# Four-stage transformer kernel on one core: identity products ahead of the stage borders, other PSUM places, waits and VectorE order there

**Profiler page.** One profiled execution on the slowest core, in us unless ns is written; L12 is line 12 of the kernel. 1 busy time (PEld: TensorE's weight loads), 2 busy tenths in 40 slices (PEclk: granted clock), 3 DMA queues, 4 the chain that ended last, 5 costly groups with the idle time before them and its releaser, 6 DMA issues.

```text
span 1110.2 us, 21270 instructions
## 1 busy us (share of the span) xinstructions
PE 1085.6 (98%) x8510; PEld 1019.6 (92%) x8510; DVE 763.3 (69%) x1023; ACT 547.6 (49%) x699; POOL 209.7 (19%) x222
## 2 busy tenths in 40 slices
PE   8999999899989999998999999999999999999997
PEld 8999999798989999997999999999999899999996
DVE  5756665886679877656775898566558557666664
ACT  6435433667666344345684643344443555443343
POOL 0006000031069995000000497000000000000000
PEclk9999999999999999998999999999999999999999
DMA  7765445242346554452334565554434235545531
GB/s 254 288 244 193 171 175 206 97 166 77 120 153 236 220 193 171 176 205 86 127 146 152 215 222 177 202 188 170 170 120 169 95 115 192 206 170 182 202 145 38
DMA packets 34976, 189.63 MB, mean 171 GB/s; under 512 B 3824, under 2 KB 4592, under 8 KB 18544
## 3 DMA queue, kind: packets, MB, share of 16 engines
q1 hardware_dynamic: 32624, 181.48, 45.4%
q10 hardware_dynamic: 2016, 6.43, 1.7%
q0 software_dynamic: 288, 1.05, 0.3%
HBM read 187.90 MB, written 1.05 MB: 170 GB/s over the span
## 4 chain that ended last, share of the span: by engine, by line
PE 90%; DVE 4%; ACT 4%; issue 1%; DMA 0%; SPq 0%; ACTq 0%; DVEq 0%
PE ps L491 43%; PE ps L538 20%; PE ps L569 10%; PE ps L668 5%; PE ps L512 2%; PE ps L591 2%; DVE gu_low L1598 2%; ACT gu_high L1040 1%; PE ps L457 1%; PE ps L619 1%; PE ps L924 1%; PE ps L955 1%; PE ps L650 1%; ACT hT_high L1094 0%; DMA gu_raw<-in_wgu 0%
## 5 line engine op out<-in xcount | busy, mean ns | idle before, releaser
L491 PE MATMUL ps<-hT_high,gu_high 128*128 128x256 f32 x1344 | 380.4, 283 | 1.2 <-DVE gu_low L1598 1.2
L491 PE MATMUL ps<-hT_high,gu_low 128*128 128x256 f32 x1344 | 380.3, 283 | 0.0
L491 PE MATMUL ps<-hT_low,gu_high 128*128 128x256 f32 x1344 | 380.3, 283 | 0.0
L491 PEld LDWEIGHTS ps<-hT_high,gu_high 128*128 128x128 f32 x1344 | 257.6, 192 | 4.8 <-DVE gu_low L1598 1.4
L491 PEld LDWEIGHTS ps<-hT_low,gu_high 128*128 128x128 f32 x1344 | 257.7, 192 | 3.1
L491 PEld LDWEIGHTS ps<-hT_high,gu_low 128*128 128x128 f32 x1344 | 257.7, 192 | 0.0
L1119 ACT ACTIVATE gu_high<-gu_raw 128x2048 fp32r<-128x2048 f32 x86 | 164.8, 1916 | 127.9 <-PE ps L491 126.7
L1706 DVE TENSOR_TENSOR gu_low<-gu_raw,gu_high 128x2048 fp32r<-128x2048 f32 x85 | 199.9, 2352 | 15.8 <-ACT gu_high L1119 15.7
L1690 DVE TENSOR_TENSOR ffn_s<-scratch,ps 128x256 f32<-128x256 f32 x88 | 36.9, 419 | 165.3 <-PE ps L491 165.3
L1111 ACT ACTIVATE ffn_s<-ffn_s 128x256 f32<-128x256 f32 x88 | 36.8, 418 | 215.1 <-DVE ffn_s L1685 215.0
L1127 ACT ACTIVATE dn_high<-dn_raw 128x1024 fp32r<-128x1024 f32 x84 | 88.9, 1058 | 59.3 <-PE ps L538 59.3
(11 more groups left out here) (312 smaller groups left out, 1892.4 us busy)
## 6 DMA issues: line engine op xcount, KB each, us to landing
gu_raw<-in_wgu SPq DMA_DIRECT2D x126, 1024.0 KB, 4.8
dn_raw<-in_wdn SPq DMA_DIRECT2D x88, 512.0 KB, 5.2
x<-in_x SPq DMA_DIRECT2D x2, 512.0 KB, 5.3
gu_raw<-in_wgu SPq DMA_DIRECT2D x2, 512.0 KB, 6.2
scratch<-in_glu ACTq DMA_DIRECT2D x1, 1024.0 KB, 6.6
scratch<-in_biasM ACTq DMA_DIRECT2D x1, 1024.0 KB, 5.4
out_x<-scratch SPq DMA_DIRECT2D x4, 256.0 KB, 2.6
s5in<-in_s5in ACTq DMA_DIRECT2D x1, 768.0 KB, 4.2
```

Of the source, the lines that this page charges most:

```text
L491: i = nc.tensor.matmul(bank(4 + 2 * w + h)[:, 0:SEQ], gu[pw_][:, sl, o:o + P], hT[px][:, k, :], start=(pw_, px, k) == (0, 0, 0), stop=(pw_ ...
```

**Timings so far.**

| what | value |
| --- | --- |
| time, median of 3 runs | 1112.12 us (1110.68 to 1113.28) |
| time of the profiled execution | 1111.99 us |
| span of the profiled execution | 1110.2 us |
| TensorE busy | 1085.6 us (98% of the span) |
| VectorE busy | 763.3 us (69%) |
| ScalarE busy | 547.6 us (49%) |
| TensorE's share of the chain that ended last | 90% |
| mean granted TensorE clock | 0.991 |
| granted clock, 8.00 to 12.15 us (start) | 0.65 |
| granted clock, 204.90 to 209.99 us (start of the first mixing stage) | 0.77 |
| granted clock, 510.40 to 516.20 us (start of the second mixing stage) | 0.65 |
| the ten products of zeros at the start (L714, two records each) | 4.64 us for 20 records |

**Reference program.**

```python
def first_block(x, ...):
    f = _swiglu(_rmsnorm(x, ffn1_pre_g), ffn1_w_gate, ffn1_w_up, ffn1_w_down)
    x = x + 0.5 * _rmsnorm(f, ffn1_post_g)
    h = _rmsnorm(x, mix_pre_g)
    qkv = h @ w_qkv                       # first mixing stage: two kinds of attention
    ...
    x = x + _rmsnorm(heads @ w_out, mix_post_g)
    f = _swiglu(_rmsnorm(x, ffn2_pre_g), ffn2_w_gate, ffn2_w_up, ffn2_w_down)
    return x + 0.5 * _rmsnorm(f, ffn2_post_g)

def second_block(x, ...):
    for layer in range(2):
        h = rms_norm(x, ...)
        x = x + (ab_mixer if layer % 2 == 0 else cd_mixer)(h, ...)
        h = rms_norm(x, ffn_norm[layer])
        x = x + swiglu(h, ffn_w_gate[layer], ffn_w_up[layer], ffn_w_down[layer])
    return rms_norm(x, final_norm)
```

**Modification.**

`fill` puts products of the identity with itself into TensorE's order at three places: seven behind the first transposes of the start, and five and three ahead of the two first transposes at the borders into the first and the second mixing stage. At these two borders a chunk has half a bank for itself in an alternating order (`chunk`), each chunk is waited for alone (`chunk_done`), and all transposes of the second column half move behind the third chunk's products. In the last item of the first two feed-forward stages the split of the coming weight item is made in two halves, the first of which waits for the gate product alone. In `after_ffn` the product of bank 1 with the gain moves behind the first piece of `x`, and two waits for ScalarE's squares go. At the border into the second feed-forward stage the split of the next weights moves between the chunks 0 to 3 and 4 to 7.

```diff
...
         def by_gate(buffer):
             return buffer[:, 0, :].rearrange("p (w n) -> p w n", w=2)
+        def chunk(n, c):
+            return ps[:, 512 * (4 + c % 4) + c // 4 * SEQ:][:, 0:SEQ] if n in (1, 3) else \
+                ps[:, 2048 + c * SEQ:2048 + (c + 1) * SEQ]
+        def chunk_done(n, c):
+            return KC * n + (c if n in (1, 3) else c // 2 * 2 + 1) + 1
         block = ctx.enter_context(nc.Block())
...
                         pe.wait_ge(s["x_loaded%d" % h], 16)
                     elif c % 4 == 0:
                         wait_x(pe, n - 1, 2 * t + h)
-                    at_ = (c % 2) * SEQ + t * P
-                    i = nc.tensor.transpose(bank(4 + c // 2)[:, at_:at_ + P], x[:, t, c * P:(c + 1) * P],
+                    i = nc.tensor.transpose(chunk(n, c)[:, t * P:(t + 1) * P], x[:, t, c * P:(c + 1) * P],
                                             ident[:, :])
-                    if t == 1 and c % 2 == 1:
+                    if t == 1:
                         i.then_inc(s["hT_psum"], 1)
+            def fill(n, b):
+                for _ in range(n):
+                    nc.tensor.matmul(bank(b)[:, SEQ:SEQ + P], ident[:, :], ident[:, :], start=True, stop=True)
             def broadcast_rinv(k, b):
...
                 sl = item % 2
                 pe.wait_ge(s["gu_split"], item + 1)
                 for k in range(KC):
+                    wait_hT(n, k)
                     if k == 3:
                         after_three()
-                    wait_hT(n, k)
                     for h in range(2):
                         for pw_, px in PASSES:
                             wk = gu[pw_][:, sl, k * SEQ:(k + 1) * SEQ]
...
                                                  start=(pw_, px, k) == (0, 0, 0),
                                                  stop=(pw_, px, k) == (1, 0, KC - 1))
                 i.then_inc(s["proj_done"], 1)
+            def rest_of_x(n):
+                transposes(n, 0, 1)
+                transposes(n, 1, 1)
             def rope_transposes(k):
...
             pe.wait_ge(s["ident_loaded"], 16)
             for t in range(TT):
                 transposes(0, t, 0)
-            def rest_of_x(n):
-                transposes(n, 0, 1)
-                transposes(n, 1, 1)
+            fill(7, 1)
             ffn(0, 0, lambda: rest_of_x(0))
+            fill(5, 7)
             transposes(1, 0, 0)
+            fill(3, 7)
             transposes(1, 1, 0)
-            transposes(1, 0, 1)
-            project_first(0, 1, False, lambda: transposes(1, 1, 1))
+            project_first(0, 1, False, lambda: rest_of_x(1))
             for v in range(1, 3):
                 project(0, v, False)
             for k in range(3):
...
             ffn(1, 2, lambda: transposes(2, 1, 1))
+            fill(5, 7)
             transposes(3, 0, 0)
+            fill(3, 7)
             transposes(3, 1, 0)
-            transposes(3, 0, 1)
             def stick_scores(b):
...
                 return (s["rg_done"], k + 1) if k < 4 else (s["sbo_done"], k - 3)
-            project_first(1, 3, True, lambda: transposes(3, 1, 1))
+            project_first(1, 3, True, lambda: rest_of_x(3))
             broadcast_rinv(2, 7)
             for v in range(1, 4):
                 project(1, v, True)
...
             def norm_out(n, chunks=range(KC)):
                 for c in chunks:
-                    act.wait_ge(s["hT_psum"], 4 * n + c // 2 + 1)
-                    nc.scalar.activation(hT[0][:, c, :], bank(4 + c // 2)[:, c % 2 * SEQ:(c % 2 + 1) * SEQ],
-                                         ACT.Copy, scale=col(COL_GAIN + n * KC + c)) \
+                    act.wait_ge(s["hT_psum"], chunk_done(n, c))
+                    nc.scalar.activation(hT[0][:, c, :], chunk(n, c), ACT.Copy, scale=col(COL_GAIN + n * KC + c)) \
                       .then_inc(s["hT_high"], 1)
             def ffn(f, side={}):
...
                     if not late:
                         silu()
-                    if not static or base + i + 2 < N_ITEMS:
+                    if static and i == FCH - 1 and f < 2:
+                        act.wait_ge(gu_loaded[sl], arrived(base + 2))
+                        act.wait_ge(s["gate_ready"], plain(G0 + 1))
+                        nc.scalar.activation(gu[0][:, sl, 0:GU // 2], gu_raw[:, sl, 0:GU // 2], ACT.Copy) \
+                          .then_inc(s["last_half"], 1)
+                        act.wait_ge(s["up_ready"], plain(G0 + 1))
+                        nc.scalar.activation(gu[0][:, sl, GU // 2:], gu_raw[:, sl, GU // 2:], ACT.Copy) \
+                          .then_inc(s["gu_high"], 1)
+                    elif not static or base + i + 2 < N_ITEMS:
                         act.wait_ge(gu_loaded[sl], arrived(base + 2))
                         act.wait_ge(s["up_ready"], plain(G0 + 1))
                         nc.scalar.activation(gu[0][:, sl, :], gu_raw[:, sl, :], ACT.Copy) \
...
             post_mix_square(2)
             post_mix_square(1)
             post_mix_square(3)
-            norm_out(2)
+            norm_out(2, range(4))
             gu_high(FFN_ITEM[1] + 1)
+            norm_out(2, range(4, KC))
             norm(2)
             dn_high_first(1)
...
             def norm_low(n, chunks=range(KC)):
                 for c in chunks:
-                    dve.wait_ge(s["hT_high"], KC * n + c // 2 * 2 + 2)
+                    dve.wait_ge(s["hT_high"], chunk_done(n, c))
                     nc.vector.scalar_tensor_tensor(
-                        hT[1][:, c, :], bank(4 + c // 2)[:, c % 2 * SEQ:(c % 2 + 1) * SEQ],
+                        hT[1][:, c, :], chunk(n, c),
                         col(COL_GAIN + n * KC + c), hT[0][:, c, :], ALU.mult, ALU.subtract) \
                       .then_inc(s["hT_low"], 1)
...
                         row_scale((0, 1, 3, 5)[f], 1)
                     nc.vector.tensor_tensor(sil_s[:, h, :], gate[:, 0:SEQ], rB[:, :], ALU.mult) \
                       .then_inc(s["gate_scaled"], 1)
+                    halves = static and i == FCH - 1 and f < 2
+                    sl = (base + i) % 2
+                    if halves:
+                        dve.wait_ge(s["last_half"], f + 1)
+                        nc.vector.tensor_tensor(gu[1][:, sl, 0:GU // 2], gu_raw[:, sl, 0:GU // 2],
+                                                gu[0][:, sl, 0:GU // 2], ALU.subtract)
                     dve.wait_ge(s["up_ready"], plain(G0 + 1))
                     if not static or G0 + i >= 2:
                         dve.wait_ge(s["act_ready"], plain(G0 - 1))
...
                     dve.wait_ge(s["act_high"], plain(G0 + 1))
                     nc.vector.tensor_tensor(act_s[1][:, h, :], prod_s[:, h, :], act_s[0][:, h, :],
                                             ALU.subtract).then_inc(s["act_ready"], 1)
-                    sl = (base + i) % 2
-                    if not static or (base + i + 2 < N_ITEMS and (f, i) != (2, FCH - 1)):
+                    if halves:
+                        dve.wait_ge(s["gu_high"], plain(base + 3))
+                        nc.vector.tensor_tensor(gu[1][:, sl, GU // 2:], gu_raw[:, sl, GU // 2:],
+                                                gu[0][:, sl, GU // 2:], ALU.subtract).then_inc(s["gu_split"], 1)
+                    elif not static or (base + i + 2 < N_ITEMS and (f, i) != (2, FCH - 1)):
                         dve.wait_ge(s["gu_high"], plain(base + 3))
                         nc.vector.tensor_tensor(gu[1][:, sl, :], gu_raw[:, sl, :], gu[0][:, sl, :],
                                                 ALU.subtract).then_inc(s["gu_split"], 1)
...
                 for k in (0, 2):
                     wait_bank(dve, p, k)
                     gained(p, k)
-                dve.wait_ge(s["psq_done"], 3 * p + 1)
-                gained(p, 1)
                 row_factor(p, 0)
                 normed_x(p, 0)
+                gained(p, 1)
                 row_factor(p, 1)
                 normed_x(p, 2)
                 normed_x(p, 1)
                 norm_low(p + 1, range(2))
-                dve.wait_ge(s["psq_done"], 3 * p + 2)
                 gained(p, 3)
                 norm_low(p + 1, range(2, 3))
                 normed_x(p, 3)
...
             dve.wait_ge(s["psq_done"], 6)
             gained(1, 3)
             normed_x(1, 3)
-            norm_low(2)
-            gu_low(FFN_ITEM[1] + 1)
+            norm_low(2, range(4))
+            dve.wait_ge(s["gu_high"], FFN_ITEM[1] + 2)
+            gu_low_half(FFN_ITEM[1] + 1, 0)
+            norm_low(2, range(4, KC))
+            gu_low_half(FFN_ITEM[1] + 1, 1)
             norm_rows(2)
             next_splits(1)
             ffn(1)
```

(2 more changed lines are left out.)

**Effect.** Change in run time: -0.46%.

The changed kernel takes 1106.11 us (median of 6 runs, 1105.44 to 1107.51), the kernel before, run beside it, 1111.13 us (6 runs, 1109.99 to 1113.28). The ratio is 0.9954, 95% interval 0.9944 to 0.9965: 0.46% faster. The profiled execution took 1105.69 us, with a span of 1103.6 us against 1110.2 us before, so the two spans lie 6.6 us apart where the medians lie 5.0 us apart.

What follows compares the result with a forecast made beforehand. TensorE was taken to bound the kernel, with 98% of the span. Terms of 2.3, 3.0, 0.7 and 1.0 us made 7.0 us, less 1.3 us lost again, leaving 5.7 us: 1106.4 us, range 1103.0 to 1109.8.

Steps and rivals of the forecast that it cites:

- The step on the first product: Borders into the first and second mixing stages: first product starts 1.1 us and 1.2 us earlier.
- The step on the slow products: First 18 products of both mixing stages run at 0.13 us, saving 1.1 and 1.8 us; later transposes about 0.1 us.
- The step on the second feed-forward stage: Second feed-forward stage: TensorE's 1.2 us wait for split weights shrinks by 0.7 us.
- The step on the start: Start of the kernel, where the clock also falls: an estimated 1.0 us saved.
- The step on what is lost again: Mixing stages: VectorE and ScalarE take turns with TensorE, so 1.3 us of the saving is lost again.
- The way to a slower end: Identity products at lower clock hold transposes: 1.5 us each border, 1 us at start; about 1115 us; chance 0.07 slower.

**Why the time came out as predicted, and which terms were off.**

**The main cause.** The change saves 5.0 us of 1111.1 us, and the largest single part of that comes from TensorE keeping its upper clock at the borders into the first two mixing stages. In the kernel before, TensorE stood waiting for x there, the granted clock fell, and over the first 18 projection products it was 0.65 and 0.50 of full speed; in the changed kernel products of the identity stand in the wait, and the granted clock over the 18 products is 1.00. Taking the identity products out of the changed kernel, with x still finished as early as that kernel has it, brought the low clock back (0.67 and 0.50) and cost 0.76 and 2.30 us at the two borders; putting them alone into the old kernel won 0.96 and 1.99 us there. The mean granted clock of the timed runs points the same way: 0.990 to 0.994 in 28 runs of the kernel before, 0.992 to 0.996 in ten of the changed kernel without identity products, 0.994 to 0.999 in the 35 runs of the six kernels that have them at both borders.

The clock is not the whole of it. Beside a kernel before of 1112.28 us on the same chip, the identity products alone gave 1110.21 us, and all the rest of the change without them 1109.34 us: the earlier x, the chunks waited for singly and the order of the split win about as much as the identity products do.

The Trainium skill, page "TensorE: Matmul & The Clock Gate", section "What's actually happening", says that the gate has two states, 1.2 GHz when idle and 2.4 GHz when busy. The trace agrees where a whole stretch lies at one level (0.50 and 1.00). Values between are stretches that hold a change: in the one at 0.65 in the kernel before the products start 0.21 us apart until 207.0 us and 0.12 us apart from 207.3 us on.

**The split of the two borders.** From the last output product to the end of the first projection, the stretch went from 13.42 to 11.47 us (1.95 us won) and from 14.80 to 11.84 us (2.96 us won). Three sources add up, read from kernels with parts of the change: identity products 0.96 and 1.99 us, chunks waited for singly in alternating banks and the later transposes behind them 0.35 and 0.34 us, the earlier x (halved split, order of VectorE) 0.64 and 0.63 us. Three further kernels with these two borders as changed repeat the stretches, 11.48 to 11.49 us and 11.85 us.

**The step on the first product.** It was to start 1.1 us earlier at the first border and 1.2 us at the second. It started 4.31 us behind the last output product instead of 5.37, and 4.31 instead of 5.63: 1.06 and 1.32 us. This held. Of it 0.64 us (0.65 at the second border) is the earlier x; VectorE could not use all of the halved split, since its first product with the gain then waits 0.51 us for TensorE's output.

**The step on the slow products.** 18 products at 0.19 and 0.23 us were to run at 0.13 us, worth 1.1 and 1.8 us. They run at 0.13 us, 2.38 and 2.39 us instead of 3.41 and 4.17 us, worth 1.03 and 1.78 us: this held. Another 0.1 us was to come at the first border from the later transposes following earlier. That failed: from the end of the 18 products to the end of the projection 0.14 us was lost instead at either border, because eight transposes stand there now (0.85 us until the next product) where four stood (0.36 and 0.38 us), and the shorter wait for the chunk behind them does not pay for all of that. So the borders gave 1.95 us for a forecast of 2.3 us and 2.96 us for 3.0 us.

**The step on the second feed-forward stage.** A wait of 1.2 us for split weights was to shrink by 0.7 us. It went altogether, and the stretch shrank by 0.97 us, the items behind it by another 0.25 us; with the old order put back there the wait returned (0.9 us), and both gains went. This term was sized too low, 0.7 us for 1.2 us.

**The step on the start.** 1.0 us was put down for it as an estimate; the two profiles differ by 0.34 us there, and in the timed runs nothing of it shows: the ratio to the kernel before is 0.9954 (0.9944 to 0.9965) with seven identity products at the start and, on another chip, 0.9953 (0.9939 to 0.9966) with none. The term left out that the first weights do not land at the same moment in every run: ScalarE could begin on them between 6.55 and 8.80 us in eight profiles. In the four profiles with seven identity products the clock stayed up where the weights came at 7.89 and 8.08 us, and 1.4 us were saved (10.34 us instead of 11.7 us from the first weight product on); where they came at 8.67 and 8.80 us the clock fell, and nothing was saved. Twelve instead of seven gave 0.9929 (0.9915 to 0.9942), 1105.35 us against 1107.55 us with none on the same chip.

**The step on what is lost again.** 1.3 us was to be lost in the mixing stages because VectorE and ScalarE take turns there with TensorE. In that way 0.38 us was lost, in the first mixing stage: the third projection waits for its split weights, and VectorE comes to that split only behind the norm's row factors and the tables. These lines of VectorE, in the profile after, are the chain there (start us, us, what):

```profile
209.63 0.16 DVE L1662 RECIPROCAL small<-small 128x1 f32<-128x1 f32 x1 [0.73 <-ACT small L1081]
209.71 2.22 DVE L1863 TENSOR_TENSOR scratch<-scratch 128x256 f32<-128x256 f32 x8
...
214.62 2.28 DVE L1624 TENSOR_TENSOR gu_low<-gu_raw,gu_high 128x2048 fp32r<-128x2048 f32 x1
```

The row factor is 1.91 us earlier than before (211.54 us), and so are the split and TensorE, whose own lead had been 2.29 us. This loss belongs to the change: from the end of the first projection to the start of the fourth it takes 12.51 to 12.53 us in all six profiles of the changed kernel and its variants, and 12.15 us in the two that have the chunks and transposes of the kernel before. Another 0.50 us went in this profile at the end of that stage, where ScalarE waits for weights that are still on their way:

```profile
303.47 1.92 ACT L1058 ACTIVATE gu_high<-gu_raw 128x2048 fp32r<-128x2048 f32 x1 [1.83 <-DMA gu_raw<-in_wgu]
```

This one is no effect of the change. With twelve identity products at the start the same instruction comes 1.35 us earlier and does not wait for the load:

```profile
302.12 1.92 ACT L1058 ACTIVATE gu_high<-gu_raw 128x2048 fp32r<-128x2048 f32 x1 [1.33 <-PE ps L688]
```

The old kernel with identity products alone comes there later, at 306.66 us, and does wait for it. The wait stands in four of the eight profiles. So the term was sized too high: 1.3 us for 0.38 us that the change itself loses.

**The sum.** It was 7.0 us less 1.3 us, 5.7 us, and 1106.4 us. The profiles give 6.5 us for the start, the two borders and the second feed-forward stage together with the first items behind it (0.34 + 1.95 + 0.97 + 0.25 + 2.96), less 0.9 us lost (0.38 + 0.50), so 5.6 us. The other 1.0 us between the two spans lies in parts that the change does not touch, 0.83 us of it in the third mixing stage of the kernel before; the same stretch is as long in two of the changed kernels' profiles and short in the others, so it is no effect of the change. What recurs in the traces as an effect of the change, without the start, is 5.75 us (1.95 + 2.96 + 0.97 + 0.25 less 0.38); the interval of the timed runs, 0.9944 to 0.9965, is 3.9 to 6.2 us. That the total agreed within 0.3 us is owed in part to luck, as errors cancel: the start and the first border were put too high, the second feed-forward stage too low, and the loss behind them too high.

**The way to a slower end** that was named, identity products at the lower clock that hold up the transposes, did not come: five take 1.27 us at the upper clock and end 0.2 us before the piece of x that the transposes wait for, and the first projection product starts 4.31 us behind the last output product with them and without. The time given for it was added up wrongly: 1.5 us at each border and 1 us at the start make 4 us, which from 1112.1 us is 1116.1 us and not about 1115 us.

**What stays open.** The earlier x shows in the traces (0.64 and 0.63 us), but not in the timed runs: without it 1106.37 us and a ratio of 0.9955 (0.9941 to 0.9969) against 0.9954 (0.9944 to 0.9965) for the whole change; intervals this wide can hide 1.3 us. Single chunk waits, other PSUM places and later transposes were not taken apart: only their sum, 0.35 and 0.34 us, is known.

**What to carry to other kernels.**

Where a busy TensorE waits a few microseconds at a stage border, look at the granted clock behind the wait, not only at the wait: here the slow products behind it cost 2.8 us at the two borders, where finishing x earlier won 1.3 us. Products with no use but to keep the engine busy were free here, as they ended before what it waited for arrived; size them to a late arrival, since seven at the start saved nothing in the two profiles whose weights came late. Twelve were profiled once, with weights at 7.22 us, so that twelve are enough for later weights is not shown. Judge changes of under a microsecond by the distance between two fixed places in the trace, because a run's start can move by more than that.

**What the runs showed of the hardware.**

The same idle time did not always bring the same clock. At the start TensorE idled 2.3 us ahead of the first weight product both in the kernel before and in the changed kernel without identity products; in the first the granted clock then fell (0.56 from 9 to 11 us), in the second it stayed at 1.00, though the two have the same order at the start. The Trainium skill, page "TensorE: Matmul & The Clock Gate", section "What's actually happening", calls the number of slow products at the start of a kernel run-variable; these two profiles agree, with slow products in the one and none in the other. At the border into the second feed-forward stage, which has no identity products, the clock stayed at 1.00 in six of eight profiles and fell in two, which cost 1.2 us each (16.79 us instead of 15.59, and 15.86 instead of 14.62).

The first weights, asked for at 1.9 us in every profile, were ready for use between 6.55 and 8.80 us.
